# Moving the scale and shift of the prompt tokens from ScalarE to GpSimd

### What is the reference?

```python
def _forward(x, c, pos, past_k, past_v, past_conv, params):
    ...
    for i in range(DEPTH):
        mod = jax.nn.silu(c) @ w_ada[i] + b_ada[i]
        sh1, sc1, g1, sh2, sc2, g2 = jnp.split(mod[:, None, :], 6, axis=-1)
        h = x * (1 + sc1) + sh1
        ...
        mix, k, v, conv_state = _mixer(h, pos, w_in[i], ...)
        x = _layernorm(DN_ALPHA * x + g1 * mix, ln1_g[i], ln1_b[i])
        h = x * (1 + sc2) + sh2
        f = (jax.nn.silu(h @ w_gate[i]) * (h @ w_up[i])) @ w_down[i]
        x = _layernorm(DN_ALPHA * x + g2 * f, ln2_g[i], ln2_b[i])
```

### What does the change do?

GpSimd gets one more instruction per tile, ahead of its two: scale and shift of the 512 prompt tokens into `hf`. ScalarE no longer writes `hf`. It computes scale and shift once more, straight from `x` into the high part of the prompt tokens, and rounds only the 64 sample tokens from `hf`. VectorE's subtraction waits for both of GpSimd's results besides ScalarE's.

```diff
@@ GpSimd, modulate
                     x_ready(pool, l, q, kt)
                     need(pool, s["h_lo"], (2 * l + q) * KT + kt + 1 - HF)
+                    nc.gpsimd.tensor_scalar(hf[:, kt % HF, 0:SEQ], x[:, kt, 0:SEQ], h_mul[:, kt, 0:1], h_add[:, kt, 0:1],
+                                            ALU.mult, ALU.add).then_inc(s["h_f"], 1)
                     st.link(nc.gpsimd.tensor_tensor(hs, xs, h_mul[:, kt, 1:].unsqueeze(2).to_broadcast([P, NB, NT]), ALU.mult))
@@ ScalarE, modulate
-                def scaled(kt):
-
-                    x_ready(act, l, q, kt)
-                    need(act, s["h_lo"], (2 * l + q) * KT + kt + 1 - HF)
-                    nc.scalar.activation(hf[:, kt % HF, 0:SEQ], x[:, kt, 0:SEQ], ACT.Identity, scale=h_mul[:, kt, 0:1],
-                                         bias=h_add[:, kt, 0:1]).then_inc(s["h_f"], 1)
-
-                def high(k):
-
-                    act.wait_ge(s["h_f"], nth(l, "h_f", q * KT + k))
+                for k in range(KT):
+                    x_ready(act, l, q, k)
+                    nc.scalar.activation(h_hi[:, k, 0:SEQ], x[:, k, 0:SEQ], ACT.Identity, scale=h_mul[:, k, 0:1],
+                                         bias=h_add[:, k, 0:1])
                     act.wait_ge(s["hs_f"], nth(l, "hs_f", q * KT + k))
-                    nc.scalar.activation(h_hi[:, k, :], hf[:, k % HF, :], ACT.Copy).then_inc(s["h_hi"], 1)
...
+                    nc.scalar.activation(h_hi[:, k, SEQ:T], hf[:, k % HF, SEQ:T], ACT.Copy).then_inc(s["h_hi"], 1)
@@ VectorE, modulate
                         k = kt - 1
+                        dve.wait_ge(s["h_f"], nth(l, "h_f", q * KT + k))
+                        dve.wait_ge(s["hs_f"], nth(l, "hs_f", q * KT + k))
                         dve.wait_ge(s["h_hi"], nth(l, "h_hi", q * KT + k))
```

More of the change, by code:

```diff
@@ L517, in modulate @@
             def modulate(l, q):
-                def scaled(kt):
-                    x_ready(act, l, q, kt)
-                    need(act, s["h_lo"], (2 * l + q) * KT + kt + 1 - HF)
-                    nc.scalar.activation(hf[:, kt % HF, 0:SEQ], x[:, kt, 0:SEQ], ACT.Identity, scale=h_mul[:, kt, 0:1],
-                                         bias=h_add[:, kt, 0:1]).then_inc(s["h_f"], 1)
-                def high(k):
-                    act.wait_ge(s["h_f"], nth(l, "h_f", q * KT + k))
-                    act.wait_ge(s["hs_f"], nth(l, "hs_f", q * KT + k))
-                    nc.scalar.activation(h_hi[:, k, :], hf[:, k % HF, :], ACT.Copy).then_inc(s["h_hi"], 1)
[L532 to L539, removed]
+                for k in range(KT):
+                    x_ready(act, l, q, k)
+                    nc.scalar.activation(h_hi[:, k, 0:SEQ], x[:, k, 0:SEQ], ACT.Identity, scale=h_mul[:, k, 0:1],
+                                         bias=h_add[:, k, 0:1])
+                    act.wait_ge(s["hs_f"], nth(l, "hs_f", q * KT + k))
+                    nc.scalar.activation(h_hi[:, k, SEQ:T], hf[:, k % HF, SEQ:T], ACT.Copy).then_inc(s["h_hi"], 1)
             def restore(kt, g, b):
```

### What did one profiled run look like?

How to read it: one execution, slowest core, us unless ns; L and a number is a source line. 1 busy time by engine, 2 the same in 40 slices (tenths; PEclk the granted TensorE clock), 3 DMA queues, 4 the chain that set the end, 5 groups by cost and what they waited for, 6 DMA issues and landing times.

```text
span 1595.1 us, 26688 instructions
## 1 busy us (share of the span) xinstructions
PE 1508.3 (95%) x11600; PEld 1373.3 (86%) x11600; DVE 767.0 (48%) x1210; ACT 557.5 (35%) x880; POOL 88.0 (6%) x104
## 2 busy tenths in 40 slices
PE   6999988989999999999998999879899999999996
PEld 2887766979999999999988977659699999999995
DVE  1798883563222222222337988935733233322233
ACT  3425565243322222211135355752533222221122
POOL 1000000210000000001002000002100000000100
PEclk7999999989999999999999999999899999999998
DMA  9567243514333443353224272423122222222221
GB/s 381 177 166 175 93 186 146 193 66 159 146 133 145 159 158 144 126 178 105 65 74 132 71 129 93 191 114 126 40 80 80 89 84 80 80 83 87 76 74 60
DMA packets 59524, 197.18 MB, mean 124 GB/s; under 512 B 22544, under 2 KB 22928, under 8 KB 48400
## 3 DMA queue, kind: packets, MB, share of 16 engines
q1 hardware_dynamic: 59408, 195.48, 36.9%
HBM read 187.27 MB, written 8.18 MB: 123 GB/s over the span
## 4 chain that ended last, share of the span: by engine, by line
PE 85%; DVE 6%; ACT 5%; issue 2%; DMA 1%; POOL 0%; SPq 0%; DVEq 0%; ACTq 0%; POOLq 0%
PE ps L1235 68%; PE ps L1343 3%; PE ps L1612 2%; PE ps L1255 2%; PE ps L1380 1%; PE ps L1354 1%; DVE sb_y L879 1%; PE ps L1412 1%; ACT sb_E L593 1%; PE ps L1489 1%; DMA sb_big<-w_ada 1%; PE ps L1264 1%; DVE sb_x L989 1%; DVE sb_x L963 1%; PE ps L1401 1%
## 5 line engine op out<-in xcount | busy, mean ns | idle before, releaser
L1235 PE MATMUL ps<-sb_h,sb_w_hi 128*128 128x288 f32 x4224 | 766.6, 298 | 0.0
L1235 PEld LDWEIGHTS ps<-sb_h,sb_w_hi 128*128 128x128 f32 x4224 | 623.7, 188 | 48.5 <-issue 47.4
L1235 PE MATMUL ps<-sb_h,sb_w_lo 128*128 128x288 f32 x2112 | 450.3, 294 | 0.0
L843 DVE TENSOR_TENSOR sb_w_lo<-sb_w_raw,sb_w_hi 128x1024 fp32r<-128x1024 f32 x192 | 234.8, 1225 | 367.5 <-ACT sb_w_hi L511 367.2
L1235 PEld LDWEIGHTS ps<-sb_h,sb_w_lo 128*128 128x128 f32 x2112 | 338.4, 188 | 0.0
L511 ACT ACTIVATE sb_w_hi<-sb_w_raw 128x1024 fp32r<-128x1024 f32 x192 | 202.0, 1053 | 311.7 <-PE ps L1235 293.8
L879 DVE SCALAR_TENSOR_TENSOR sb_y<-sb_uP,sb_vec,sb_y 128x512 f32<-128x512 f32 x240 | 164.9, 746 | 0.5
L1235 PE MATMUL ps<-sb_a_hi,sb_w_hi 128*128 128x288 f32 x704 | 151.6, 296 | 0.0
L1235 PE MATMUL ps<-sb_a_lo,sb_w_hi 128*128 128x288 f32 x704 | 150.1, 294 | 0.0
L1235 PE MATMUL ps<-sb_a_hi,sb_w_lo 128*128 128x288 f32 x704 | 150.0, 294 | 0.0
L807 ACT ACTIVATE sb_a_hi<-sb_af 128x576 fp32r<-128x576 f32 x44 | 30.2, 686 | 267.1 <-DVE sb_af L1190 267.1
(11 more groups left out here) (195 smaller groups left out, 1286.4 us busy)
## 6 DMA issues: line engine op xcount, KB each, us to landing
sb_w_raw<-w_mix SPq DMA_DIRECT2D x144, 512.0 KB, 3.5
sb_ring<-w_ada SPq DMA_DIRECT2D x40, 1024.0 KB, 5.7
sb_w_raw<-w_dn SPq DMA_DIRECT2D x32, 512.0 KB, 3.6
sb_ring<-vc_d SPq DMA_DIRECT2D x12, 1024.0 KB, 6.7
sb_big<-w_ada SPq DMA_DIRECT2D x8, 1024.0 KB, 12.1
sb_ring<-kc_d SPq DMA_DIRECT2D x8, 1024.0 KB, 7.9
sb_w_raw<-w_dn SPq DMA_DIRECT2D x16, 384.0 KB, 3.2
sb_cache_a<-kc_d SPq DMA_DIRECT2D x4, 1024.0 KB, 7.8
```

Of the source, the lines that this page charges most:

```text
L843: nc.vector.tensor_tensor(w_lo[:, g % NW, :], w_raw[:, g % NR, :], w_hi[:, g % NW, :].bitcast(F32), ALU.subtract)\
L1235: ins = nc.tensor.matmul(z[:, i], a[:, g % NW, w], b[:, k0 + k, i * H:(i + 1) * H], start=first and k == 0 and t == 0, stop=last and k == ...
```

### How long did it take before?

| what | value |
|---|---|
| time, median of 3 runs | 1596.75 us (1595.83 to 1597.28) |
| the profiled execution, its own time | 1596.85 us |
| its span in the trace | 1595.1 us |
| TensorE matmuls busy | 1508.3 us, 95% |
| VectorE busy | 767.0 us, 48% |
| ScalarE busy | 557.5 us, 35% |
| GpSimd busy | 88.0 us, 6% |
| chain that ended last, shares of the span | TensorE 85%, VectorE 6%, ScalarE 5% |

### What was predicted before the run?

Low parts in four modulation stages, paced by GpSimd and VectorE taking turns: 2.7 us a tile, 18.9 for 9.5 over seven steps, plus 1.5 first tile, less 1.5 to 2 absorbed; about 9 a stage, 36 total, 1633 us (1608 to 1668).

### What happened to the run time?

Change in run time: +0.61%.

The changed kernel took 1607.43 us (median of 5 runs, 1603.40 to 1610.31) beside 1597.28 us for the kernel before (5 runs, 1595.83 to 1598.10). The ratio is 1.0061, with a 95% interval of 1.0043 to 1.0079: slower by about 10 us. The profiled execution took 1610.31 us itself, the slowest of the five, and its span is 1608.4 us.

A forecast was written before the change was run, and what follows sets the result against it.

The forecast's parts named there:

- The direction and the mechanism: Residual modulation: GpSimd, taking turns with VectorE's subtraction, slows low parts and TensorE passes it on; slower by over 0.2%, chance 0.93.
- The cost of a tile: Modulation stages: 1.2 us new operation, 0.6 two short ones, 0.75 subtraction, about 0.15 between instructions, 2.7 us a tile.
- each turn: GpSimd stands still while VectorE subtracts, so the two engines alternate and each tile includes the subtraction's 0.75 us.
- absorbed: End of each modulation stage: TensorE's backlog there absorbs 1.5 to 2 us of the delay.
- The row that the price was taken from: GpSimd operation with two tensor inputs, 2341 ns for 576 columns, read as 2.1 us for 512, upper bound of the estimate.
- The later first tile: Start of each modulation stage: the first tile comes about 1.5 us later.
- The first stage was taken for all four: First stage's low parts, 1.36 us per tile before, 9.5 us over seven steps; its loss of about 9 us counted four times.
- The sum: Four modulation stages: about 9 us lost in each, 36 us over four, giving 1633 us.
- The low end of the range: 1608 us, standing for a new GpSimd operation of about 0.6 us.
- The way to the other side: New operation at memset's rate without holding up VectorE: pace 1.2 us, about 1 us gained per stage, 1593 us; faster 0.04.

### Why was the prediction right and where it was wrong?

The main cause of the measured loss of 10 us is that GpSimd became the engine that sets the pace of the modulation stages, and that one of its operations in each tile is held up by VectorE's subtraction. Each tile costs it 1.88 us: 1.39 us of its own work and 0.49 us of waiting for the subtraction. When the subtraction took its second operand from PSUM, so that the two no longer stood in each other's way, GpSimd needed 1.38 us a tile and the kernel took 1600.81 us in place of 1607.43, with no difference from the kernel before that can be measured (ratio 1.0008, 0.9990 to 1.0026). So GpSimd's own 1.39 us would have cost nothing; the turn does. The same edit in the kernel before changed nothing (ratio 1.0003), and the new operation done twice gave 2.63 us a tile and 1631.07 us.

The Trainium skill, page "SBUF — State Buffer", section "Who interferes with whom", says that a VectorE instruction with two SBUF inputs contends with a GpSimd instruction that reads SBUF, and that one with at most one SBUF input doesn't, outside the 2-port performance modes. The traces agree: 0.79 us for a GpSimd multiplication beside the subtraction with two SBUF inputs, 0.30 us beside the one that reads PSUM.

Point by point:

- **The direction and the mechanism** were right. The prediction said that the pace of the low parts counts, that GpSimd takes it over, that it takes turns with the subtraction, and that TensorE passes the delay on. All four are in the traces.
- **The cost of a tile was mis-sized, and this is the step that failed.** The prediction put the new 128x512 operation at 1.2 us, between a two-input operation (2.1) and a memset (0.5); it measured 0.77. It charged each turn with the whole subtraction, 0.75 us, and 0.15 us between instructions; a turn costs GpSimd 0.49, and the 0.77, 0.30 and 0.30 us records fit into 1.39 us. That makes 1.88 us where 2.7 was forecast, and over seven steps 13.0 us in the first stage where 18.9 was forecast. With 1.88 us in its own sum (13.2 in place of 9.5, 1.5 for the first tile, 1.5 to 2 absorbed) the prediction would have come to 3.2 to 3.7 us a stage and 1610 to 1612 us, so this step makes most of the miss.
- **The row that the price was taken from held a turn itself.** The two-input operation of 2341 ns, scaled to 2.1 us, was not undisturbed: all six of its kind in the kernel before began just behind the start of one of VectorE's weight splits, which read two SBUF operands as the subtraction does. In the changed kernel one of the six began ahead of its split, and took 1.43 us. The first pair of lines is from the kernel before, the second from the changed one:

```profile
300.67 1.22 DVE L843 TENSOR_TENSOR sb_w_lo<-sb_w_raw,sb_w_hi 128x1024 fp32r<-128x1024 f32 x1
300.83 2.34 POOL L495 TENSOR_TENSOR sb_acc_x<-sb_acc_x,sb_x 128x576 f32<-128x576 f32 x1 [5.19 <-DVE sb_x L930]
...
312.73 1.43 POOL L497 TENSOR_TENSOR sb_acc_x<-sb_acc_x,sb_x 128x576 f32<-128x576 f32 x1 [5.20 <-DVE sb_x L919]
313.65 1.60 DVE L830 TENSOR_TENSOR sb_w_lo<-sb_w_raw,sb_w_hi 128x1024 fp32r<-128x1024 f32 x1 [1.00 <-ACT sb_w_hi L513]
```

  So the waiting was counted twice, once in the price and once as a turn. Midway between 1.27 us (1.43 scaled to 512 columns) and the memset's 0.5 lies about 0.9 us, an estimate nearer to the 0.77.
- **The later first tile** was forecast at 1.5 us. In the first stage it was 1.53 (36.37 - 31.04 against 34.12 - 30.32, each counted from the completed multipliers), as GpSimd's first operation ended only after two weight splits in a row. That the number agrees is in part luck: in two other profiles without the change (with the extra matmuls, and with the subtraction from PSUM) the first low part of this stage came after 4.59 us in place of 3.80. In the second stage it was 0.5 us (3.61 against 3.11 from the first normalisation).
- **The first stage was taken for all four.** That was wrong: in the other three VectorE also normalises in the loop and splits a weight tile in the middle of it (a step of 2.57 us before and 2.5 to 2.9 after), and the pace before was 1.67 us there (11.7 us over seven steps), not 1.36. So in the second stage the seven steps grew by only 2.3 us, to 14.0. On the other hand TensorE absorbed 1.6 us of the delay in the first stage, as forecast, but in the second only 0.2 (the last low part 2.77 us later, the end 2.57).
- **The sum** was 9 us a stage, 36 in all, for 1633 us. The stages lost 3.47, 2.57, 3.16 and 2.64 us, 11.84 in the profiled execution, and the median 10.15. The low end of the range, 1608 us, stood for a GpSimd operation of 0.6 us. The prediction's own sum gives more for it: 2.1 us a tile, 14.7 in place of 9.5, 1.5 for the first tile less 1.5 to 2 absorbed, about 5 us a stage and 1617 us. Even so the end lay too high: at the measured 0.77 us the result is already below it, as the charge for turns was too large.
- **The way to the other side** (the memset's rate and no hold-up) did not come, but half of it was tried: without the hold-up, at 0.77 us an operation, the loss disappears and no gain comes in its place.

Taking work off ScalarE gave nothing. With GpSimd's new operation kept and ScalarE's rounding left in one pass over the whole tile, as before, the kernel took 1607.04 us. ScalarE waits for GpSimd in either form.

TensorE's clock has a small share. In the third stage the mean granted clock was 0.64, a mix of the levels of 1.2 and 2.4 GHz, and four matmuls in a row took 1.16 us until, at 861 us, they fell to 0.69. With extra matmuls that held it at 0.84 the stage was 1.3 us shorter, but the kernels with and without the change, both with those matmuls, stayed 10.06 us apart. In the last three stages together the change cost 8.37 us without those matmuls and 6.44 us with them, so about 2 us of the loss in the stages is the clock's, perhaps a little more, as it stayed between 0.81 and 0.89 even then. In the fourth stage the matmuls raised the mean granted clock from 0.74 to 0.89 and took 0.08 us off. Without the change they raised it from 0.79 to 0.96 there and the stage stayed at 20.42 us. In the kernel's time this share can't be seen: the stretch between the third and the fourth stage, where the kernels do the same work, runs from 283.0 to 290.7 us over the profiles, and that is more than the share.

### What carries over to other kernels?

Before giving GpSimd work beside VectorE, look at what VectorE runs in the same stretch: if it is an operation with two SBUF inputs, count GpSimd's own time plus a turn, and compare that sum with the pace of the engine that is relieved. An engine with 6% busy time over the span can still have no room in the one stretch that counts; here 1.88 us a tile stood against 1.36. Before pricing an operation from a row, look at what the other engine ran beside that row: 2.34 us behind a weight split was 1.43 without it. And price each stage from its own rows, since stages with the same code can have other limits.

### What did the runs show of the hardware that was not expected?

- A GpSimd operation with one tensor input and two steps of arithmetic took 0.77 us for 512 columns, 1.5 ns a column, while one with two tensor inputs took 1.43 us for 576, 2.5 ns a column, where it came ahead of VectorE's weight split, and 2.34 us where it came behind one.
- A turn is not symmetric. The subtraction that met a running GpSimd operation (35.43 against 34.99 to 35.76) grew from 0.75 to 0.94 us, while the GpSimd operation behind it grew from 0.30 to 0.79.
- GpSimd can wait for two VectorE instructions that follow closely: in the changed kernel an operation that began 0.02 us behind the start of a pair of splits took 2.90 us in place of 0.77, and one at 853.69 us beside a split and a subtraction 2.43. It doesn't always: at 364.06, beside the same pair of a split and a subtraction, it took 1.81 us and the subtraction 1.16 in place of 0.75. What decides between the two is open.
- The mixer stretch of the second layer varied by several microseconds from profile to profile with the same instructions: 284.4 us in the kernel before, 285.4 in the changed one, 288.4 in the changed one with the subtraction from PSUM, 290.7 in the changed one with the extra matmuls. Its mean granted clock was 0.97, 0.97, 0.96 and 0.95 in this order, so the length goes with TensorE's clock; why the clock differed there is open.
